# Hybrid decoder layer on one core: rotary decode scores with the queries as weights, rotary keys turned in jobs of their own

## The chip, the core and the metric

The kernel runs on one core of one Trainium2 chip. The metric is the device time of one execution in microseconds. The engines named here are TensorE (PE; its weight loads are shown apart as PEld), VectorE (DVE), ScalarE (ACT), GpSimd (POOL) and the DMA queues. PE writes its results to PSUM, and ACT and DVE take them out of there.

## What is computed

One inference step of a layer with two groups of heads, for a prompt of 512 tokens and for 8 decode sequences of one token each, with 4096 cached tokens per sequence. The part around the change is the decode attention of one sequence:

```python
lat = concat([cache_lat[pages], lat_new])          # 4097 x 128, paged
kr  = concat([cache_kr[pages], kr_new])            # 4097 x 32, rotated keys, paged
kv  = (lat @ w_ukv).reshape(n, 8, 64 + 64)
k_nope, v = rms_norm(kv[..., :64], k_nope_g), kv[..., 64:]
sc  = (einsum('qhd,khd->hqk', qn, k_nope)
       + einsum('qhd,kd->hqk', qr, kr)) * ATTN_SCALE
out = einsum('hqk,khd->qhd', softmax(sc), v)
```

The second einsum is the one whose code changes: 8 rotary queries of 32 numbers against 4096 rotary keys of 32 numbers, for each of 8 sequences.

## The kernel before

The kernel runs in stages: loads and modulation, input projection, recurrence, then a decode stage of eight units, then output projection and MLP. A unit `u` does two things interleaved by hand: the decode attention of sequence `u`, and one head of the prompt's attention.

A sequence's 4096 cached tokens are 32 tiles of 128, in 8 groups `g` of 4 tiles `n`. Here "tile (g, n)" is one of them. Per group, PE turns four latent tiles and one block of four rotary key tiles (`transposes`, five transposes into one PSUM buffer of two banks; the code's transposes are recorded under the helper line L891). ACT copies them out twice (L1674 to `turned`, 640 columns wide, and L1675 as the high part `latH`), and POOL makes the low part `latL`. This runs two groups ahead. Then, per tile, PE makes six products of 128x260 (L1292, two halves each of high x high, high x low and low x high). ACT squares their first 512 columns (L1718) and copies out 8 further columns of scores (L1722), and DVE adds the squares by head (L2286).

The rotary scores come with the first tile of each group: the turned key block is the weights, and the 32 columns of `QBD` (the queries of four key tiles as a block diagonal) stream past it (L1288, fp32, so two passes each). ACT copies those 32 columns to `srd` (L1721).

These jobs share three PSUM buffers in strict rotation. `unit_jobs` writes the order of jobs in a unit, one turning job and four tiles per group, `key_job` numbers it over all units, and job `j` uses buffer `j % 3`. `kclaim` lets PE into a buffer when the job three places earlier has been taken out by ACT (`key_free`), and `kfull` lets ACT start when PE has filled it.

The fourth PSUM pair serves the prompt's head, and its work stands at fixed tiles of the unit. Those that matter here: PE turns the head's query and key after tile (0, 0). ACT copies these to SBUF after tile (0, 2) (`head_in`, L1681 and L1683, 512 columns each). PE spreads the score maximum after tile (2, 0) for `u > 0` (`spread_max`, L1242, a product of 8 rows). PE turns probabilities after tiles (3, 3) and (7, 0). After tile (4, 0) PE does the value product of the former sequence (`pv`, L1253, four column strips of 32).

## Time and profile before

| | us |
|---|---|
| median of three executions | 954.38 |
| the three | 950.71, 954.71, 954.38 |
| profiled execution, its time | 952.71 |
| its span, first to last instruction | 950.9 |
| PE busy in the span | 925.4 |
| DVE, ACT, POOL busy | 636.7, 517.1, 183.4 |
| decode stage, first to last tile product | 182.2 to 482.6 |

A row of a timeline gives the start in us from the span's beginning, the length, engine, line, operation, what was written and read, and how many instructions in a row were merged. A length of a PE row runs to the modelled end of the last matmul; matmuls overlap, so what one costs is read from the distance between starts.

### The profile page before, as it was taken

Reading aid. Unit: us, or ns where it says so; the run is one execution under the profiler, and the core shown is the slowest. Engines: PE = TensorE matmul, PEld = TensorE weight load, DVE = VectorE, ACT = ScalarE, POOL = GpSimd, SP = SyncE. Lnnn points to the kernel's source line nnn. Section 1 sums busy time; section 2 is a strip of 40 time slices with the busy share of each in tenths; the row PEclk is TensorE's granted clock in tenths of the full one; section 3 lists DMA queues with packets and bytes.
Section 4 is the critical chain, followed back from the end, with each engine's and each line's share of the span. In section 5 each row is a group of like instructions: output and inputs, shape, how many; then the busy total and the mean of one; then the engine's idle time right before and its main releaser. Section 6 shows DMA issues by size and latency. Waiting matters only on the chain.

```text
span 950.9 us, 20276 instructions
## 1 busy us (share of the span) xinstructions
PE 925.4 (97%) x7880; PEld 864.1 (91%) x7880; DVE 636.7 (67%) x1240; ACT 517.1 (54%) x1152; POOL 183.4 (19%) x163
## 2 busy tenths in 40 slices
PE   5899999999999999999999999999999999999998
PEld 3588876799999999999899999999999999999997
DVE  2793378488888888888854577777777777713121
ACT  2414845699889889889853344444444442312111
POOL 0032322323433334333420300000010001000000
PEclk9899999999999999999999999999999999999999
DMA  9986732400221203202131523333333332742202
GB/s 341 334 271 222 222 133 89 157 2 23 91 83 52 90 24 111 90 23 90 45 90 34 116 50 97 99 97 96 93 88 88 88 88 61 187 122 62 65 4 90
DMA packets 106802, 100.14 MB, mean 105 GB/s; under 512 B 7127, under 2 KB 95455, under 8 KB 104638
## 3 DMA queue, kind: packets, MB, share of 16 engines
q1 hardware_dynamic: 102934, 77.91, 28.2%
q0 software_dynamic: 3456, 20.97, 6.2%
q8 instruction: 49, 0.80, 0.3%
q10 hardware_dynamic: 340, 0.27, 0.1%
q14 instruction: 23, 0.19, 0.1%
HBM read 96.41 MB, written 2.94 MB: 104 GB/s over the span
## 4 chain that ended last, share of the span: by engine, by line
PE 88%; DVE 6%; ACT 2%; DMA 2%; issue 1%; SPq 0%; POOL 0%; DVEq 0%; ACTq 0%; POOLq 0%
PE ps L896 51%; PE ps L1292 20%; PE ps L891 7%; PE ps L929 2%; PE ps L1253 2%; PE ps L1189 2%; DMA RW<-w_ada 2%; PE ps L1068 1%; PE ps L902 1%; PE ps L1288 1%; DVE RB L2008 1%; PE ps L1215 1%; DVE input_low L1941 1%; DVE up_weights_low L2383 0%; DVE small L1982 0%
## 5 line engine op out<-in xcount | busy, mean ns | idle before, releaser
L896 PE MATMUL ps<-normed_high,up_weights_high 128*128 128x260 f32 x704 | 142.5, 284 | 0.5 <-DVE normed_low L2404 0.5
L896 PE MATMUL ps<-normed_high,up_weights_low 128*128 128x260 f32 x704 | 142.4, 284 | 0.0
L896 PE MATMUL ps<-normed_low,up_weights_high 128*128 128x260 f32 x704 | 142.1, 284 | 0.0
L1799 ACT ACTIVATE up_weights_high<-RW 128x1024 fp32r<-128x1024 f32 x44 | 46.6, 1060 | 128.1 <-PE ps L896 128.1
L842 POOL TENSOR_TENSOR latents_low<-RB,latents_high 128x512 fp32r<-128x512 f32 x64 | 82.8, 1294 | 163.7 <-ACT latents_high L1675 163.5
L1292 PE MATMUL ps<-key_weights_high,latents_high 128*128 128x260 f32 x512 | 113.3, 302 | 0.1
L896 PEld LDWEIGHTS ps<-normed_high,up_weights_high 128*128 128x128 f32 x704 | 109.0, 189 | 1.1 <-DVE normed_low L2404 1.0
L896 PEld LDWEIGHTS ps<-normed_high,up_weights_low 128*128 128x128 f32 x704 | 109.0, 189 | 0.0
L896 PEld LDWEIGHTS ps<-normed_low,up_weights_high 128*128 128x128 f32 x704 | 108.7, 189 | 0.0
L1292 PE MATMUL ps<-key_weights_high,latents_low 128*128 128x260 f32 x512 | 103.1, 283 | 0.0
L1292 PE MATMUL ps<-key_weights_low,latents_high 128*128 128x260 f32 x512 | 103.1, 283 | 0.0
L1292 PEld LDWEIGHTS ps<-key_weights_high,latents_high 128*128 128x128 f32 x512 | 78.8, 189 | 3.3 <-issue 1.4
L1292 PEld LDWEIGHTS ps<-key_weights_high,latents_low 128*128 128x128 f32 x512 | 79.1, 189 | 0.0
L1292 PEld LDWEIGHTS ps<-key_weights_low,latents_high 128*128 128x128 f32 x512 | 78.5, 188 | 0.0
L2383 DVE TENSOR_TENSOR up_weights_low<-RW,up_weights_high 128x1024 fp32r<-128x1024 f32 x44 | 54.9, 1250 | 35.0 <-ACT up_weights_high L1799 30.5
L896 PE MATMUL ps<-hidden_high,down_weights_high 128*128 128x260 f32 x352 | 71.5, 284 | 1.3 <-issue 1.3
L883 POOL COPY UT<-RW 128x10 f32 x44 | 24.7, 561 | 243.6 <-ACT RW L1822 243.6
L896 PE MATMUL ps<-hidden_high,down_weights_low 128*128 128x260 f32 x352 | 70.8, 282 | 0.0
L896 PE MATMUL ps<-hidden_low,down_weights_high 128*128 128x260 f32 x352 | 70.7, 282 | 0.0
L2286 DVE TENSOR_REDUCE FS<-kvT 128x8 f32<-128x512 f32 x86 | 58.4, 679 | 14.5 <-ACT kvT L1718 14.0
L2286 DVE TENSOR_REDUCE FS<-qrot 128x8 f32<-128x512 f32 x85 | 57.8, 680 | 11.3 <-ACT qrot L1718 10.5
L2286 DVE TENSOR_REDUCE FS<-krT 128x8 f32<-128x512 f32 x85 | 57.8, 679 | 10.2 <-ACT krT L1718 9.9
(350 smaller groups left out, 2084.4 us busy)
## 6 DMA issues: line engine op xcount, KB each, us to landing
RW<-w_ada SPq DMA_DIRECT2D x24, 1024.0 KB, 6.5
RW<-w_up SPq DMA_DIRECT2D x44, 512.0 KB, 5.2
RW<-w_down SPq DMA_DIRECT2D x8, 1408.0 KB, 7.2
RW<-w_in SPq DMA_DIRECT2D x11, 512.0 KB, 6.1
RB<-w_o SPq DMA_DIRECT2D x8, 512.0 KB, 4.4
RB<-x_prompt SPq DMA_DIRECT2D x2, 1024.0 KB, 12.1
o_y_p<-RB SPq DMA_DIRECT2D x4, 448.0 KB
cst<-consts SPq DMA_DIRECT2D x1, 844.5 KB, 9.3
```

The source lines that it names most:

```text
L842: nc.gpsimd.tensor_tensor(latL[:, r, :], turned[:, r, 0:4 * P], latH[:, r, :].bitcast(F32), ALU.subtract).then_inc(s_lo, 1)
L883: nc.gpsimd.tensor_copy(UT[:, bass.ds(FT * g + 2 * i + e, 1), :], UU[e][:, g, NP:UW]).then_inc(s_ut, 1)
L891: return nc.tensor.transpose(out, in_, ident[0:n, 0:n])
L896: last = mm(ps[j % 4][rows[0]:rows[1], h, 0:H], lhsT, src[:, h * H:(h + 1) * H], start=start, stop=stop)
L902: mm(scratch, ones, cst[:, 0:2 * P], start=True, stop=True)
L929: last = mm(flat(j)[32 * g:32 * g + 32, 0:256], cT[:, k, :], ring[:, q if n < 2 else q % 2, kk, 256 * g:256 * g + 256], start=(k == 0), st ...
L1189: last = mm(bank(name)[:, at:at + w], headq[0:QK, P * n:P * n + P], headk[0:QK, 0:w], start=True, stop=True)
L1253: last = mm(bank("pv")[r:r + GROUP, 0:KV], snd_all[e][0:rows, HEADS * n:HEADS * n + GROUP], lat[e][:, n, :] if n < KTILES else new_lat, st ...
L1292: last = mm(kslot(j)[:, h, 0:KWW], a[:, r, P * n:P * n + P], b[:, e, h, :], start=(i == 0), stop=(i == 2))
L1799: A(wuH[:, KT * g:KT * g + KT, :], wup[:, c, KT * g:KT * g + KT, :], ACT.Copy).then_inc(s_whi, 1)
L2286: V.tensor_reduce(ssd[e][:, HEADS * c:HEADS * c + HEADS], sqd[(KTILES * u + c) % 3].rearrange("p (m d) -> p m d", d=NOPE), AX.X, ADD).then ...
L2383: V.tensor_tensor(wuL[:, KT * g:KT * g + KT, :], wup[:, c, KT * g:KT * g + KT, :], wuH[:, KT * g:KT * g + KT, :].bitcast(F32), SUB).then_i ...
```

## The change

The products of rotary keys and queries change sides. The block-diagonal queries become the weights, 32 columns wide, and the turned keys stream past, 128 columns at a time. One call of `rope_products` does four blocks of four key tiles, one in each strip of 32 PSUM partitions, which is half a sequence. The keys are no longer turned with the latents: two new jobs per unit, `r`, turn four blocks each, after the turning job of groups 1 and 5, and ACT copies them to `kr_turned`. The products stand at tiles (2, 1) and (6, 1). ACT copies the 128 columns of scores to `rope_scores`, and at tiles (4, 1) and (7, 1) PE turns them back, so that keys lie on partitions again, and ACT copies them to `srd`. A turning job of latents has four transposes, its first copy is 512 columns wide, and the 8 products at the first tiles of the groups and their copies are gone. A unit has 42 jobs where it had 40, in the same rotation over three buffers.

```diff
 NG = 8
 GT = [4] * NG
-UNIT = NG + KTILES
+ROPE_AT = (1, 5)
+ROPE_PRODUCTS_AT = ((2, 1), (6, 1))
+ROPE_TURNED_AT = ((4, 1), (7, 1))
+UNIT = NG + KTILES + len(ROPE_AT)
...
     for g in range(NG):
         order.append(("t", g + 2) if g + 2 < NG else ("tn", g + 2 - NG))
+        if g in ROPE_AT:
+            order.append(("r", ROPE_AT.index(g)))
         order += [("k", 4 * g + n) for n in range(GT[g])]
...
                 if g == 0:
-                    pe.wait_ge(s_krc[e], 8 * (u + 2 - e))
                     pe.wait_ge(s_lat[0][e], 8 * (u + 2 - e))
...
                 for n in range(GT[g]):
-                    tr(kflat(j)[:, P * n:P * n + P], lat[e][:, 4 * g + n, :], P)
-                tr(kflat(j)[:, 512:512 + P], kr_[e][:, 4 * g:4 * g + 4, :].rearrange("p c d -> p (c d)"), P).then_inc(key_full[j % 3], 1)
+                    last = tr(kflat(j)[:, P * n:P * n + P], lat[e][:, 4 * g + n, :], P)
+                last.then_inc(key_full[j % 3], 1)
+
+            def turn_rope_keys(u, r):
+
+                j, e = key_job(u, "r", r), u % 2
+                kclaim(j)
+                if r == 0:
+                    pe.wait_ge(s_krc[e], 8 * (u + 2 - e))
+                for n in range(4):
+                    c = 16 * r + 4 * n
+                    last = tr(kflat(j)[:, P * n:P * n + P], kr_[e][:, c:c + 4, :].rearrange("p c d -> p (c d)"), P)
+                last.then_inc(key_full[j % 3], 1)
+
+            def rope_products(u, r, j):
+
+                kfree(pe, key_job(u, "r", r))
+                for n in range(4):
+                    mm(kslot(j)[GROUP * n:GROUP * n + GROUP, 0, KWW:KWW + P], QBD[:, u, :, :].rearrange("p c h -> p (c h)"), kr_turned[:, n, :], start=True, stop=True)
+
+            def turn_rope_scores(u, r, j):
+
+                g, n = ROPE_PRODUCTS_AT[r]
+                kfree(pe, key_job(u, "k", 4 * g + n))
+                tr(kslot(j)[:, 1, KWW:KWW + P], rope_scores, P)
...
+                    if g in ROPE_AT:
+                        turn_rope_keys(u, ROPE_AT.index(g))
                     kfree(pe, key_job(u, "t", g))
...
                         kclaim(j)
-                        if n == 0:
-
-                            mm(kslot(j)[:, 0, KWW:KWW + 4 * HEADS], turned[:, r, 4 * P:5 * P], QBD[:, u, :, :], start=True, stop=True)
+                        if (g, n) in ROPE_PRODUCTS_AT:
+                            rope_products(u, ROPE_PRODUCTS_AT.index((g, n)), j)
+                        if (g, n) in ROPE_TURNED_AT:
+                            turn_rope_scores(u, ROPE_TURNED_AT.index((g, n)), j)
...
-                A(turned[:, r, :], kflat(j)[:, 0:5 * P], ACT.Copy).then_inc(s_tT, 1)
+                A(turned[:, r, :], kflat(j)[:, 0:4 * P], ACT.Copy).then_inc(s_tT, 1)
...
+                    if g in ROPE_AT:
+                        j = key_job(u, "r", ROPE_AT.index(g))
+                        kfull(act, j)
+                        A(kr_turned[:, :, :].rearrange("p g n -> p (g n)"), kflat(j)[:, 0:4 * P], ACT.Copy).then_inc(key_free[j % 3], 1)
...
-                        if n == 0:
-                            w = HEADS * GT[g]
-                            A(srd[u % 2][:, HEADS * c:HEADS * c + w], kflat(j)[:, KWW:KWW + w], ACT.Copy)
+                        if (g, n) in ROPE_PRODUCTS_AT:
+                            A(rope_scores, kslot(j)[:, 0, KWW:KWW + P], ACT.Copy)
+                        if (g, n) in ROPE_TURNED_AT:
+                            r = ROPE_TURNED_AT.index((g, n))
+                            A(srd[u % 2][:, P * r:P * r + P], kslot(j)[:, 1, KWW:KWW + P], ACT.Copy)
```

The rest of the diff moves the SBUF places of `lat`, `kr_`, `turned`, `rope_scores` and `kr_turned`.

How the order of instructions changes is shown at three places of unit 1; the other units repeat them.

PE before, from tile (0, 3) to the start of tile (1, 1). The names ps0 to ps2 are the three rotating PSUM buffers; ps3 is the head's pair. L891 is a transpose, L1292 a tile product, L1288 the rotary product, L1189 the head's scores:

```order
L1292 MATMUL ps1<-key_weights_high_51,latents_high_49 128x260 x2
L1292 MATMUL ps1<-key_weights_low_52,latents_high_49 128x260 x2
L1292 MATMUL ps1<-key_weights_high_51,latents_low_50 128x260 x2
L891 MATMUL ps2<-cst,RW 128x128 x5
L1288 MATMUL ps0<-QBD,RB 128x32
L1292 MATMUL ps0<-key_weights_high_51,latents_high_49 128x260 x2
L1292 MATMUL ps0<-key_weights_low_52,latents_high_49 128x260 x2
L1292 MATMUL ps0<-key_weights_high_51,latents_low_50 128x260 x2
L891 MATMUL ps3<-cst,FS 8x128
L1189 MATMUL ps3<-sq 128x384
L1189 MATMUL ps3<-sq 128x128
L1292 MATMUL ps1<-key_weights_high_51,latents_high_49 128x260 x2
```

PE after, the same place (the transposes' line is now L899, the tile products' L1325, the head's scores' L1197):

```order
L1325 MATMUL ps0<-key_weights_high_51,latents_high_49 128x260 x2
L1325 MATMUL ps0<-key_weights_low_52,latents_high_49 128x260 x2
L1325 MATMUL ps0<-key_weights_high_51,latents_low_50 128x260 x2
L899 MATMUL ps1<-cst,RW 128x128 x4
L899 MATMUL ps2<-cst,RW 128x128 x4
L1325 MATMUL ps0<-key_weights_high_51,latents_high_49 128x260 x2
L1325 MATMUL ps0<-key_weights_low_52,latents_high_49 128x260 x2
L1325 MATMUL ps0<-key_weights_high_51,latents_low_50 128x260 x2
L899 MATMUL ps3<-cst,FS 8x128
L1197 MATMUL ps3<-sq 128x384
L1197 MATMUL ps3<-sq 128x128
L1325 MATMUL ps1<-key_weights_high_51,latents_high_49 128x260 x2
```

Before, the buffer of tile (0, 3) was claimed again by tile (1, 1), after a turning job, a whole tile and the head's scores; now it is claimed by tile (1, 0), after two turning jobs.

ACT before, from tile (0, 2) to the copies of the next turning job (L1718 and L1722 take a tile out, L1681 and L1683 are `head_in`, L1674 and L1675 copy the turning job):

```order
L1718 ACTIVATE qrot<-ps0 128x512
L1722 ACTIVATE RB<-ps0 128x8
L1681 ACTIVATE sq<-ps3,small 96x512
L1683 ACTIVATE sq<-ps3 64x512
L1718 ACTIVATE krT<-ps1 128x512
L1722 ACTIVATE RB<-ps1 128x8
L1674 ACTIVATE RB<-ps2 128x640
L1675 ACTIVATE latents_high_49<-ps2 128x512
```

ACT after, the same place (lines L1755 and L1761, L1714 and L1716, L1707 and L1708, and L1748 for the copy of the job `r`):

```order
L1755 ACTIVATE qrot<-ps2 128x512
L1761 ACTIVATE RB<-ps2 128x8
L1714 ACTIVATE sq<-ps3,small 96x512
L1716 ACTIVATE sq<-ps3 64x512
L1755 ACTIVATE krT<-ps0 128x512
L1761 ACTIVATE RB<-ps0 128x8
L1707 ACTIVATE RB<-ps1 128x512
L1708 ACTIVATE latents_high_49<-ps1 128x512
L1748 ACTIVATE RW<-ps2 128x512
```

The two copies of `head_in` stand between tiles (0, 2) and (0, 3) in both; one copy of 512 columns has come behind the turning job.

PE before, from the end of tile (2, 0) to tile (2, 1) (L1242 is `spread_max`):

```order
L1292 MATMUL ps2<-key_weights_high_51,latents_low_50 128x260 x2
L1242 MATMUL ps3<-small,cst 128x8
L1292 MATMUL ps0<-key_weights_high_51,latents_high_49 128x260 x2
L1292 MATMUL ps0<-key_weights_low_52,latents_high_49 128x260 x2
L1292 MATMUL ps0<-key_weights_high_51,latents_low_50 128x260 x2
```

PE after, the same place (L1250 is `spread_max`, L1293 `rope_products`):

```order
L1325 MATMUL ps2<-key_weights_high_51,latents_low_50 128x260 x2
L1250 MATMUL ps3<-small,cst 128x8
L1293 MATMUL ps0<-RW,QBD 32x128 x4
L1325 MATMUL ps0<-key_weights_high_51,latents_high_49 128x260 x2
L1325 MATMUL ps0<-key_weights_low_52,latents_high_49 128x260 x2
L1325 MATMUL ps0<-key_weights_high_51,latents_low_50 128x260 x2
```

The four strip products have come between `spread_max` and the tile; at (6, 1) they stand between two tiles.

## Rows read from the trace of the kernel before

**Rows 1.** Stretches: us, busy of PE, PEld, DVE, ACT, POOL, granted clock, DMA share, GB/s

```profile
294.70:332.60 37.90, 37.90 (x361) 35.98 (x360) 31.95 (x69) 33.83 (x104) 13.48 (x11) 1.00 0.20 71
...
496.10:502.90 6.80, 6.80 (x39) 6.15 (x38) 1.39 (x3) 2.22 (x4) 0.00 (x0) 0.50 0.27 76
```

**Rows 2.** Who waited for whom, 182 to 482 us: total, times, longest

```profile
PE ps L891 <- DVE RW L2257: 0.6, 1, 0.6
...
PEld ps L1292 <- ACT latents_high L1675: 0.3, 1, 0.3
```

**Rows 3.** Timeline of PE in unit 3, from the end of tile (0, 3) to tile (1, 0)

```profile
298.46 0.40 PE L1292 MATMUL ps<-key_weights_high,latents_low 128*128 128x260 f32 x2
298.70 0.71 PE L891 MATMUL ps<-cst,RW 128*128 128x128 f32 x5
299.24 0.31 PE L1288 MATMUL ps<-QBD,RB 128*128 128x32 f32 x2
...
299.70 0.40 PE L1292 MATMUL ps<-key_weights_low,latents_high 128*128 128x260 f32 x2
```

**Rows 4.** Timeline of PE in unit 3, transposes ahead of tile (7, 1)

```profile
328.31 0.38 PE L891 MATMUL ps<-cst,RW 128*128 128x128 f32 x2
...
328.77 0.40 PE L1292 MATMUL ps<-key_weights_low,latents_high 128*128 128x260 f32 x2
```

**Rows 5.** Timeline of PE in unit 3, around the product of 8 rows ahead of tile (2, 1)

```profile
304.58 0.40 PE L1292 MATMUL ps<-key_weights_high,latents_low 128*128 128x260 f32 x2
304.91 0.38 PE L1242 MATMUL ps<-small,cst 8*128 8x8 f32 x2
...
305.57 0.41 PE L1292 MATMUL ps<-key_weights_low,latents_high 128*128 128x260 f32 x2
```

**Rows 6.** Timeline of PE in unit 3, the value product in column strips and what follows

```profile
314.58 1.96 PE L1253 MATMUL ps<-RW,RB 128*32 128x128 f32 x64
316.47 0.40 PE L1253 MATMUL ps<-newrow,RB 8*32 8x128 f32 x2
316.80 0.50 PE L1292 MATMUL ps<-key_weights_high,latents_high 128*128 128x260 f32 x2
```

**Rows 7.** Timeline of ACT in unit 3, from tile (0, 2) to tile (0, 3)

```profile
298.24 0.60 ACT L1718 ACTIVATE krT<-ps 128x512 f32<-128x512 f32 x1
...
298.79 0.77 ACT L1681 ACTIVATE sq<-ps,small 96x512 f32<-96x512 f32 x1
299.45 0.58 ACT L1683 ACTIVATE sq<-ps 64x512 f32<-64x512 f32 x1
...
300.41 0.17 ACT L1722 ACTIVATE RB<-ps 128x8 f32<-128x8 f32 x1
```

**Rows 8.** Timeline of ACT and PE in unit 7, tile (5, 2) waiting for its buffer

```profile
473.33 0.63 ACT L1675 ACTIVATE latents_high<-ps 128x512 fp32r<-128x512 f32 x1
...
474.01 0.51 PE L1292 MATMUL ps<-key_weights_high,latents_high 128*128 128x260 f32 x2
...
474.36 0.41 PE L1292 MATMUL ps<-key_weights_low,latents_high 128*128 128x260 f32 x2
```

**Rows 9.** Timeline of PE and ACT in unit 3, tile (4, 3) to tile (5, 0)

```profile
318.82 0.41 PE L1292 MATMUL ps<-key_weights_high,latents_low 128*128 128x260 f32 x2
...
319.81 0.17 ACT L1722 ACTIVATE RB<-ps 128x8 f32<-128x8 f32 x1
319.87 0.71 ACT L1674 ACTIVATE RB<-ps 128x640 f32<-128x640 f32 x1
...
320.46 0.61 ACT L1675 ACTIVATE latents_high<-ps 128x512 fp32r<-128x512 f32 x1
...
320.93 0.63 ACT L1718 ACTIVATE krT<-ps 128x512 f32<-128x512 f32 x1
```

**Rows 10.** Timeline of DVE and PE in unit 3, probabilities turned after tile (3, 3)

```profile
312.04 0.29 DVE L2257 TENSOR_SCALAR RW<-RW,prep 128x128 f32<-128x128 f32 x1
...
312.45 0.93 PE L891 MATMUL ps<-cst,RW 128*128 128x128 f32 x7
```

More of the change, by code:

```diff
@@ L378, in build @@
         wv = RB[:, 3636:3636 + HEADS * VD].rearrange("p (h d) -> p h d", h=HEADS)
-        turned = RB[:, 9040:9040 + 3 * 5 * P].rearrange("p (g n) -> p g n", g=3)
+        turned = RB[:, 9040:9040 + 3 * 4 * P].rearrange("p (g n) -> p g n", g=3)
+        rope_scores = RB[:, 9040 + 3 * 4 * P:9040 + 3 * 4 * P + P]
         kwH, kwL = parts_at("key_weights", [P, 2, 2, KWW], rb_at + 4 * 6256)
@@ L423, in build @@
         woR = [RB[:, n:n + KT * P].rearrange("p (k n) -> p k n", k=KT) for n in (4176, 5200, 6256)]
-        n_lat = ALLT * P
-        n_kr = 36 * ROPE
-        lat = [RW[:, e * n_lat:e * n_lat + KTILES * P].rearrange("p (c d) -> p c d", c=KTILES) for e in (1, 0)]
-        kr_ = [RW[:, 2 * n_lat + e * n_kr:2 * n_lat + (e + 1) * n_kr].rearrange("p (c d) -> p c d", c=36) for e in range(2)]
+        n_lat = KTILES * P
+        n_kr = PAGES * ROPE
+        lat = [RW[:, e * n_lat:(e + 1) * n_lat].rearrange("p (c d) -> p c d", c=KTILES) for e in (1, 0)]
+        kr_ = [RW[:, 2 * n_lat + e * n_kr:2 * n_lat + (e + 1) * n_kr].rearrange("p (c d) -> p c d", c=PAGES) for e in range(2)]
+        kr_turned = RW[:, 2 * (n_lat + n_kr):2 * (n_lat + n_kr) + 4 * P].rearrange("p (g n) -> p g n", g=4)
+        assert 2 * (n_lat + n_kr) + 4 * P <= 10752
         sb("hidden_tail", [P, max(8, (rb_at + 4 * 2 * FT * T - nc.sbuf_base) // 4)])
@@ L816, in cached_keys @@
             def cached_keys(e, s):
-                fetch(kr_[e][:, 0:PAGES, :], ck, row_of[:, s:s + 1], s_krc[e])
+                fetch(kr_[e][:, :, :], ck, row_of[:, s:s + 1], s_krc[e])
             def cached_latents(e, s):
@@ L841, in low_latents @@
                 r = (NG * u + g) % 3
-                nc.gpsimd.tensor_tensor(latL[:, r, :], turned[:, r, 0:4 * P], latH[:, r, :].bitcast(F32), ALU.subtract).then_inc(s_lo, 1)
+                nc.gpsimd.tensor_tensor(latL[:, r, :], turned[:, r, :], latH[:, r, :].bitcast(F32), ALU.subtract).then_inc(s_lo, 1)
             def recurrent_low(k):
```

## Prediction, made before the changed kernel was run

> **What bounds the kernel now.** The change touches the decode stage alone, so I read that stage and not the averages. First the table of stretches, for one unit: PE is busy in 37.90 of 37.90 us, ACT in 33.83, DVE in 31.95, at a granted clock of 1.00 [rows 1]. Then the waits of the stage, to see whether PE's busy time hides pauses: in 300 us PE waited 0.6 us once for DVE and 0.3 us once for ACT, both in unit 7 [rows 2]. So PE sets the pace, and whatever is added to or taken from its stream in units 1 to 6 shows in the end one to one. It also means that PE has no slack in which a new wait could vanish. Last the timelines of PE and ACT, start to start, because lengths of matmul rows overlap.
>
> **The change part by part.** All sums are for one unit, with unit 3 as the example.
>
> *What PE loses.* From the start of the five transposes to the second pair of the next tile's products (the low weights) it is 299.70 - 298.70 = 1.00 us with the rotary product in between [rows 3]. Without such a product, two transposes and the first pair take 328.77 - 328.31 = 0.46 [rows 4]. A transpose is (0.71 - 0.38) / 3 = 0.11, from the lengths of five and of two [rows 3, 4]. Five transposes without the product would be 0.46 + 3 x 0.11 = 0.79, so the product costs 0.21. Eight per unit: -1.68. The key transposes stay the same in number (8 single ones become two jobs of 4): 0.
>
> *What PE gains.* Four strips of 32 columns run side by side: 64 records of the value product, 16 passes of four, take 316.47 - 314.58 = 1.89 us, 0.12 a pass of four, about what one transpose takes [rows 6]. But PE pauses where the shape of the array changes. The trace of before has no four strips alone between tiles, so I bound them by the nearest rows. The small product of 8 rows (two passes, shape changed before and after) moves the low-weights pair of the tile behind it to 305.57 - 304.58 = 0.99 after the last pair before it, against two pair distances of 0.24 (298.70 - 298.46) without: 0.51 [rows 3, 5]. The end of the value product, also two passes, takes 316.80 - 316.47 = 0.33 from one change of shape to the next [rows 6]. Four strips start some 0.02 after each other, so I take 0.51 + 0.03 = 0.54 for the block at (6, 1), and 0.33 + 0.02 = 0.35 at (2, 1), where the 8-row product has just changed the shape; bounds are 0.24 (two passes, no change of shape) and 0.54 for either. Together +0.89. Two transposes of scores: +0.22, of which nothing is hidden. Sum on PE: -1.68 + 0.89 + 0.22 = **-0.57**.
>
> The Trainium skill, page "TensorEngine Tiling (Array Packing)", section "Performance Considerations", recommends this very edit: where the streamed side is 32 wide, swap stationary and streamed operand and tile the columns four ways, for up to four times the speed. By it the products would cost 1.68 / 4 = 0.42 and not 0.89, and the sum on PE would be -1.04 and not -0.57.
>
> *ACT.* The first copy of a turning job gets 128 columns narrower: a 640-wide one takes 320.46 - 319.87 = 0.59, a 512-wide one 320.93 - 320.46 = 0.47 [rows 9], so 8 x 0.12 = 0.96 goes, and two copies of 512 bring 0.94. Eight small score copies go and four of 128 columns come; at most 0.2 is added in either direction. By total ACT stays below PE. What matters is when it lets go of buffers.
>
> *The new wait in group 1.* Jobs take three PSUM buffers in turn. The extra job `r` stands behind the turning job, so tile (1, 0) now claims the buffer of tile (0, 3), with two short jobs in between; before, a whole tile and the head's scores also lay in between, as the order shows. And ACT takes tile (0, 3) out late. It starts tile (0, 2) at once (298.24), then copies the head's query and key (298.79 and 299.45), and lets go of (0, 3) at 300.41 + 0.17 = 300.58 [rows 7]. That is 2.12 us after the start of PE's last pair of that tile, 298.46 [rows 3]. When PE has really been held by a buffer, it started 0.05 after the release (473.33 + 0.63 to 474.01) and its low-weights pair came 0.40 after the release [rows 8]. So the low-weights pair of (1, 0) comes 2.12 + 0.40 = 2.52 after 298.46. Unhindered it would be 0.24 + 0.46 + 6 x 0.11 = 1.36. **The wait is 1.16 us.** The distance 2.12 doesn't shrink when PE gets faster in group 0, because the head copies start behind tile (0, 2), which ACT takes as soon as PE ends it. Behind the waiting instruction all later tiles of the unit queue on PE, and ACT and DVE wait for those in turn; PE had no wait in units 1 to 6 that could give the time back [rows 2].
>
> *The new wait in group 5.* The same rotation, but no copies in front: (4, 3) is let go at 319.81 + 0.17 = 319.98, 1.16 after PE's 318.82 [rows 9]; 1.16 + 0.40 = 1.56 against 1.36, a wait of 0.20. Then tile (5, 1) claims the buffer of the turning job. Its copies end 0.12 sooner than 320.46 + 0.61, at 320.95, and (5, 1) has its low-weights pair at 321.35, while three pairs after that of (5, 0) it would be 318.82 + 1.56 + 0.72 = 321.10: 0.25 more. Together +0.45 (bounds 0 and 0.7, from a release 0.25 later or earlier).
>
> *Hidden.* The wait for the fetched keys moves from the head of `transposes` to group 1, later than before, and POOL's queue has the same instructions in the same order: 0. After tile (3, 3) PE turns probabilities that DVE ends at 312.33; the fourth of the transposes from 312.45 on needs that, and starts at 312.78, so 0.45 is free and 0.33 of it is used up, since group 3 loses a transpose and a rotary product (0.11 + 0.21) [rows 10]. If that cover failed, it would cost up to 0.33 a unit.
>
> *Sum.* -0.57 + 1.16 + 0.45 = **+1.04 per unit**, 8.3 for eight. Unit 0 has no 8-row product at (2, 1), so its block costs 0.54: +0.2. In unit 7 PE already waits for DVE and ACT [rows 2], so 0.3 of its relief can't be cashed. Total +8.8 us on the profiled execution's 952.71 (its span is 950.9): 961.5. The median of the runs shown is 1.7 above the profiled execution, which would make it 963.2. I take **962**.
>
> **The rivals.**
>
> *Buffers keep up (faster).* If ACT let go of (0, 3) within 1.36 - 0.40 = 0.96 us of PE's last pair, neither wait would exist and PE's own -0.57 would count: 8 x -0.57 + 0.2 = -4.4, 948.3 on the profiled execution and 950 against the median. That 0.96 is the point from which it decides. For it: ACT is idle in a tenth of the unit [rows 1]. Against it: those idle times lie elsewhere, and 2.12 is more than twice the limit [rows 3, 7]; even (4, 3), with nothing in front, has 1.16.
>
> *About no change.* The change of shape costs nothing, so that the products take four passes of four strips, 4 x 0.12 = 0.48 a unit, PE's sum is -1.68 + 0.48 + 0.22 = -0.98, and group 5 has no wait: +0.18 a unit, +1.4 in all, 954 on the profiled execution; with group 5's wait it would be +0.63 a unit, 958. The rule of the Trainium skill's page "TensorEngine Tiling (Array Packing)", cited above, points this way. For it: strips do run at 0.12 a pass of four [rows 6]. Against it: the pauses around the 8-row product [rows 5].
>
> *Slower still.* The cover at (3, 3) fails, +2.6 in all, 964; or the granted clock drops once more. It stood at 0.50, that is 1.2 GHz, for 6.8 us after the end of the decode stage [rows 1], in which half the work is lost: 3.4 us a time, 965. Against it: the clock stood at 1.00 all through unit 3, with its 1.96 us of strips [rows 1, 6].
>
> That the change doesn't do what it says is out: the order shows the blocks of four strips and the two extra jobs.
>
> **How the numbers follow.** The forecast has 0.70, buffers keep up 0.07, about no change 0.14, slower still 0.09. Half a per cent, 4.8 us, is about what a measurement of this kernel can tell from no change; against 954.38 the forecast lies 7.6 above, and 0.05 of its 0.70 (smaller waits in both groups) falls inside 4.8. So faster is 0.07, same 0.14 + 0.05 = 0.19, slower 0.65 + 0.09 = 0.74. The forecast's own bounds are the strips at 0.24 each instead of 0.89 together (-3.3), group 5 between 0 and 0.7 (-3.6, +2), and the median's distance of 1.7. With part of the case of about no change and of the slower one in it, the range is 956 to 967.
>
> **What would show it.** In the profile after: PE waits named for ACT at tile (1, 0), eight of about 0.9 to 1.2 us between the transposes and the first pair; smaller ones at (5, 0) and (5, 1); a unit of about 38.9 us instead of 37.9; the four strips 0.5 us longer at (6, 1) than a plain pair distance; ACT with more idle time in groups 1 and 5, waiting for PE. The prediction falls if PE shows no wait at (1, 0), or if the units get shorter.

## Result and profile after

| | before | after |
|---|---|---|
| median, us | 953.67 (4 executions) | 960.65 (4 executions) |
| lowest to highest | 950.71 to 954.71 | 959.62 to 962.74 |
| profiled execution, its time | 952.71 | 962.74 |
| its span | 950.9 | 960.9 |
| decode stage, first to last tile product | 299.96 | 309.52 |

The changed kernel is slower: 1.0086 times the time of before, 95% interval 1.0068 to 1.0104. The prediction was 962.0.

The page of the profile after. First the shares of the chain that ended last, by engine (before, PE had 88% of it and ACT 2%), then the group of tile products (line, operation, busy time, mean ns, idle time before it and its releaser, that is, what ended the idle time):

```profile
PE 82%; ACT 7%; DVE 5%; DMA 2%; issue 2%; SPq 0%; POOL 0%; DVEq 0%; ACTq 0%; POOLq 0%
...
L1325 PE MATMUL ps<-key_weights_high,latents_high 128*128 128x260 f32 x512 | 114.7, 305 | 8.7 <-ACT RB L1761 8.5
```

The waits in the stretch from 180 to 495 us of the kernel after, which answer to [rows 2] (total, times, longest):

```profile
PEld ps L1325 <- ACT RB L1761: 10.9, 15, 1.2
...
PE ps L1325 <- ACT RB L1761: 8.5, 9, 1.0
```

Before, no row of PE names ACT. The row of 0.3 us in [rows 2] is one of PE's weight loads, and the same view has another, of unit 0:

```profile
PEld ps L1292 <- ACT RB L1722: 0.9, 1, 0.9
```

In units 1 to 6 no row of either names ACT. Now PE waits 8.5 us, and the row names L1761, ACT's last copy out of a tile. Eight of the nine waits are at tile (1, 0), 0.93 to 1.04 each; the ninth is at (5, 0) of unit 7. The stretches of the kernel after, which answer to [rows 1]: a whole unit's length, from tile (1, 0) of unit 3 to tile (1, 0) of unit 4, and two stretches of low clock on either side of the decode stage:

```profile
305.92:344.85 38.93, 37.86 (x361) 34.87 (x362) 32.41 (x69) 33.87 (x102) 13.30 (x11) 1.00 0.20 68
...
167.50:170.90 3.40, 3.40 (x4) 0.94 (x4) 1.51 (x3) 1.46 (x5) 3.11 (x3) 0.50 1.01 414
508.80:512.20 3.40, 3.40 (x18) 3.28 (x17) 1.32 (x2) 2.22 (x4) 0.00 (x0) 0.50 0.18 52
```

The unit takes 38.93 us where it took 37.90, and PE is idle in 1.07 of it, of which 1.04 stands in one place, ahead of tile (1, 0) of unit 4. The same place of unit 3 lies just ahead of this stretch. The timelines of PE and ACT there, tile (0, 3) to tile (1, 0) of unit 3, answer to [rows 3] and [rows 7]:

```profile
303.62 0.40 PE L1325 MATMUL ps<-key_weights_high,latents_low 128*128 128x260 f32 x2
303.87 1.04 PE L899 MATMUL ps<-cst,RW 128*128 128x128 f32 x8
305.92 0.48 PE L1325 MATMUL ps<-key_weights_high,latents_high 128*128 128x260 f32 x2 [1.01 <-ACT RB L1761]
306.23 0.40 PE L1325 MATMUL ps<-key_weights_low,latents_high 128*128 128x260 f32 x2
...
303.45 0.60 ACT L1755 ACTIVATE krT<-ps 128x512 f32<-128x512 f32 x1
...
303.98 0.78 ACT L1714 ACTIVATE sq<-ps,small 96x512 f32<-96x512 f32 x1
304.64 0.59 ACT L1716 ACTIVATE sq<-ps 64x512 f32<-64x512 f32 x1
...
305.59 0.18 ACT L1761 ACTIVATE RB<-ps 128x8 f32<-128x8 f32 x1
```

PE ends tile (0, 3) with the pair at 303.62, turns eight blocks, and stands. ACT is in the two copies of the head (303.98 and 304.64) and lets go of the buffer of (0, 3) at 305.59 + 0.18 = 305.77. PE starts 0.15 later. From 303.62 to the low-weights pair at 306.23 it is 2.61, where it was 1.24 before [rows 3].

Group 5 of unit 3, which answers to [rows 9]:

```profile
324.77 0.41 PE L1325 MATMUL ps<-key_weights_high,latents_low 128*128 128x260 f32 x2
325.01 1.04 PE L899 MATMUL ps<-cst,RW 128*128 128x128 f32 x8
326.08 0.48 PE L1325 MATMUL ps<-key_weights_high,latents_high 128*128 128x260 f32 x2
326.40 0.40 PE L1325 MATMUL ps<-key_weights_low,latents_high 128*128 128x260 f32 x2
...
326.97 0.51 PE L1325 MATMUL ps<-key_weights_high,latents_high 128*128 128x260 f32 x2
...
325.77 0.17 ACT L1761 ACTIVATE RB<-ps 128x8 f32<-128x8 f32 x1
...
326.30 0.62 ACT L1708 ACTIVATE latents_high<-ps 128x512 fp32r<-128x512 f32 x1
```

Tile (5, 0) starts 0.14 after its buffer is let go (325.94), tile (5, 1) 0.05 after the end of ACT's second latent copy (326.92). Neither pause has a releaser in PE's rows, since PE's modelled end covers it; it is seen from start to start. The row of the weight loads does name it for tile (5, 0):

```profile
326.05 0.30 PEld L1325 LDWEIGHTS ps<-key_weights_high,latents_high 128*128 128x128 f32 x2 [0.24 <-ACT RB L1761]
```

The two blocks of four strips, (2, 1) and (6, 1), which answer to [rows 5, 6]:

```profile
310.77 0.40 PE L1325 MATMUL ps<-key_weights_high,latents_low 128*128 128x260 f32 x2
311.10 0.38 PE L1250 MATMUL ps<-small,cst 8*128 8x8 f32 x2
311.41 0.43 PE L1293 MATMUL ps<-RW,QBD 128*32 128x128 f32 x8
311.77 0.50 PE L1325 MATMUL ps<-key_weights_high,latents_high 128*128 128x260 f32 x2
312.11 0.40 PE L1325 MATMUL ps<-key_weights_low,latents_high 128*128 128x260 f32 x2
...
330.61 0.40 PE L1325 MATMUL ps<-key_weights_high,latents_low 128*128 128x260 f32 x2
330.94 0.43 PE L1293 MATMUL ps<-RW,QBD 128*32 128x128 f32 x8
331.30 0.50 PE L1325 MATMUL ps<-key_weights_high,latents_high 128*128 128x260 f32 x2
331.64 0.40 PE L1325 MATMUL ps<-key_weights_low,latents_high 128*128 128x260 f32 x2
```

At (6, 1) the low-weights pair comes 1.03 after the last pair before it, against 0.48 without: 0.55. At (2, 1) it is 1.34 against the 0.99 of before [rows 5]: 0.35.

**Where the time went.** I compare the distance from one tile's low-weights pair to the next tile's, before and after, at each tile of unit 3 (us, from (g, n) to the tile behind it; what isn't listed differs by at most 0.03):

| boundary behind | after minus before | what it is |
|---|---|---|
| (0, 3) | +1.36 | 0.11 for eight transposes instead of five and a product, 1.25 of wait |
| (1, 3), (2, 3), (3, 3), (5, 3), (6, 3), (7, 3) | -0.33 each, -1.98 | a transpose and a rotary product less |
| (2, 0) | +0.35 | strips |
| (4, 0) | +0.07 | transpose of scores |
| (4, 3) | +0.38 | 0.11 as above, 0.27 of wait |
| (5, 0) | +0.20 | wait |
| (6, 0) | +0.55 | strips |
| (7, 0) | +0.11 | transpose of scores |
| sum | **+1.04** | PE's own work -0.68, waits +1.72 |

The 0.11 is read in three of the experiments (e2, e3, e4), where a job `r` stands behind (2, 3) and nothing waits there (0.11 to 0.12). Over the eight units the sums are 1.19, 1.04, 1.07, 1.04, 1.09, 0.98, 1.06 and 2.09: together 9.56, the stage's own growth. Outside of the stage the two profiled executions differ by half-clock stretches that lie in other places: after begins its stage 1.86 later, behind the one at 167.50, and its rest is 1.4 shorter, with 3.4 us of half clock at 508.80 where before has 6.8 [rows 1].

The profiled executions of the experiments below show how much this is worth. From the start of the last tile product to the end of the span it is 468.6 and 468.8 us in the two that have 6.8 us of half clock some 15 us behind the stage (before, e8), 467.2 in the four that have 3.4 us there (after, e2, e6, e9), and 465.3 to 465.7 in the eight that have none there. e3 is one of these; its stretch behind the stage has a granted clock of 1.00 throughout:

```profile
483.20:550.00 66.80, 64.12 (x574) 60.42 (x574) 34.70 (x74) 25.59 (x40) 12.00 (x7) 1.00 0.41 101
```

So up to 3 us between two profiled executions lie behind the part that was changed, and a difference of that size is judged by the stage.

### The profile page after: what moved, and what is told of

It is laid out like the page before. It is cut to its first block, busy times and chain, and to the rows that moved or that the text cites. A ratio compares the mean times of both kernels' runs of the same rounds, so it can differ in the third digit from the quotient of the medians.

```text
span 960.9 us, 20332 instructions
## 1 busy us (share of the span) xinstructions
PE 926.9 (96%) x7896; PEld 855.5 (89%) x7896; DVE 641.0 (67%) x1240; ACT 517.6 (54%) x1136; POOL 181.6 (19%) x163
## 4 chain that ended last, share of the span: by engine, by line
PE 82%; ACT 7%; DVE 5%; DMA 2%; issue 2%; SPq 0%; POOL 0%; DVEq 0%; ACTq 0%; POOLq 0%
PE ps L904 51%; PE ps L1325 15%; PE ps L899 5%; DMA RW<-w_ada 2%; PE ps L937 2%; PE ps L1261 2%; PE ps L1197 2%; PE ps L1076 1%; DVE FS L2325 1%; PE ps L910 1%; ACT krT L1755 1%; ACT kvT L1755 1%; ACT qrot L1755 1%; PE ps L1223 1%; DVE input_low L1980 1%
## 5 line engine op out<-in xcount | busy, mean ns | idle before, releaser
L1325 PE MATMUL ps<-key_weights_high,latents_high 128*128 128x260 f32 x512 | 114.7, 305 | 8.7 <-ACT RB L1761 8.5
L1325 PE MATMUL ps<-key_weights_low,latents_high 128*128 128x260 f32 x512 | 103.2, 283 | 0.0
L1325 PE MATMUL ps<-key_weights_high,latents_low 128*128 128x260 f32 x512 | 103.1, 283 | 0.0
L1325 PEld LDWEIGHTS ps<-key_weights_high,latents_high 128*128 128x128 f32 x512 | 79.0, 190 | 17.2 <-ACT RB L1761 10.9
L1325 PEld LDWEIGHTS ps<-key_weights_high,latents_low 128*128 128x128 f32 x512 | 79.1, 189 | 0.0
L1325 PEld LDWEIGHTS ps<-key_weights_low,latents_high 128*128 128x128 f32 x512 | 78.6, 188 | 0.0
L891 POOL COPY UT<-RW 128x10 f32 x44 | 24.6, 560 | 243.6 <-ACT RW L1861 243.6
```

The source lines that it names most:

```text
L891: nc.gpsimd.tensor_copy(UT[:, bass.ds(FT * g + 2 * i + e, 1), :], UU[e][:, g, NP:UW]).then_inc(s_ut, 1)
L1325: last = mm(kslot(j)[:, h, 0:KWW], a[:, r, P * n:P * n + P], b[:, e, h, :], start=(i == 0), stop=(i == 2))
```

## Experiments

All are compared with the kernel before on the same chip; the medians of before were 952.3 to 952.7. The unit named in each reading is unit 3. The last column is the growth of the decode stage in the profiled execution; in all of these runs the median's distance from before lies 0.5 to 1.8 below that of the stage.

| run | edit | median, us | ratio to before, 95% interval | stage, us |
|---|---|---|---|---|
| e6 | each block of strips done twice | 963.39 | 1.0118, 1.0096 to 1.0141 | +12.53 |
| e7 | before, without the rotary product | 942.65 | 0.9904, 0.9875 to 0.9933 | -8.04 |
| e8 | after, head copies one tile later | 955.05 | 1.0032, 1.0013 to 1.0050 | +4.31 |
| e1 | after, jobs `r` at groups 0 and 5 | 953.52 | 1.0008, 0.9994 to 1.0022 | +1.89 |
| e2 | groups 1 and 3 | 960.40 | 1.0093, 1.0062 to 1.0125 | +9.11 |
| e3 | groups 0 and 3 | 952.05 | 0.9993, 0.9979 to 1.0007 | +1.27 |
| e4 | e3, second strips behind the value product | 952.05 | 0.9997, 0.9983 to 1.0011 | +1.19 |
| e5 | jobs `r` ahead of (3, 3) and (4, 1) | 952.87 | 1.0009, 0.9995 to 1.0023 | +1.98 |
| e9 | e4's places, head copies later | 957.35 | 1.0061, 1.0042 to 1.0080 | +5.56 |
| e10 | jobs `r` at (0, 0) and (4, 1), head copies later | 955.23 | 1.0036, 1.0022 to 1.0050 | +4.72 |
| e11 | e10, PE's head steps later too | 950.42 | 0.9980, 0.9966 to 0.9993 | -0.54 |
| e12 | e8, PE's head steps later too | 963.45 | 1.0108, 1.0090 to 1.0126 | +12.52 |

### Is the wait at (1, 0) the head copies on ACT? (e8)

```diff
-                        if (g, n) == (0, 2):
+                        if (g, n) == (0, 3):
                             head_in(u, "qt", headq, QK)
-                        if (g, n) == (0, 2):
+                        if (g, n) == (0, 3):
                             head_in(u, "kt", headk, NOPE)
```

> The changed kernel with ACT's two copies of the head's query and key moved from behind tile (0, 2) to behind tile (0, 3). Theory: the buffer of (0, 3) is let go 1.1 us earlier and the wait at (1, 0) shrinks from 1.2 to 0.2, but the latents' copies come 1.1 later, so the head's scores and tile (1, 1) wait instead: about 0.6 us a unit are won, -4.5 us against the changed kernel, 956. Rival (the third buffer alone, not ACT's order, makes the wait): 960.5.

The median, 955.05, is near the 956 expected. The boundary behind (0, 3) falls from +1.36 to +0.38, the same +0.38 as group 5 has with no copies in front. So 0.98 of the wait is the head copies standing before the release of (0, 3), as the rows above suggested. In exchange the next boundary has +0.34. The timelines of e8, ACT's second head copy and PE's two head steps (L899 and L1197):

```profile
301.57 0.59 ACT L1716 ACTIVATE sq<-ps 64x512 f32<-64x512 f32 x1
...
301.96 0.27 PE L899 MATMUL ps<-cst,FS 128*8 128x128 f32 x1
302.30 1.10 PE L1197 MATMUL ps<-sq 96*128 96x384 f32 x4
```

PE's head scores start 0.14 after the copy they read ends (302.16), and 0.34 behind the step before, where the two stand 0.11 apart when nothing holds them.

### What do the strips cost, passes or change of shape? (e6)

```diff
-                for n in range(4):
+                for n in (0, 1, 2, 3) * 2:
                     mm(kslot(j)[GROUP * n:GROUP * n + GROUP, 0, KWW:KWW + P], ...
```

> The changed kernel with each block of four strip products made twice in a row into the same place. Theory (what a block costs is mostly the two changes of shape, and a pass of four strips 0.12): two passes more per block, 4 x 0.12 = 0.48 a unit, +3.8 us against the changed kernel, 964.5. Rival (the strips themselves cost 0.35 to 0.54 a block): +7 us, 968.

The timeline of PE in e6 at (6, 1) of unit 3:

```profile
329.49 0.40 PE L1325 MATMUL ps<-key_weights_high,latents_low 128*128 128x260 f32 x2
329.82 0.65 PE L1293 MATMUL ps<-RW,QBD 128*32 128x128 f32 x16
...
330.74 0.40 PE L1325 MATMUL ps<-key_weights_low,latents_high 128*128 128x260 f32 x2
```

The distance is 1.25 where it was 1.03, and at (2, 1) it is 0.22 longer too. So four strips of two passes cost 0.22, 0.11 a pass of four, and the rest of 0.55 and 0.35 is what a block costs beyond its passes: 0.33 and 0.13. I read that rest as the change of shape; the runs show that it isn't the passes and that it is smaller behind another narrow product. The stage is 2.97 us longer than that of the changed kernel, nearer to the theory's 3.8 than to the rival's 7.

The Trainium skill, page "TensorEngine Tiling (Array Packing)", gives this swap, with the columns tiled four ways, in its section "Performance Considerations" and up to four times the speed in its section "Theoretical Speedup". For the passes alone the runs agree: two blocks are 0.44 a unit against eight products at 0.21, 1.68. With what a block costs beyond its passes it is 0.90 against 1.68, not twice as fast.

### How much of the rotary product's time can PE cash at all? (e7)

In the kernel before, the rotary product, its copy and its addition are taken out:

```diff
-                        if n == 0:
-                            mm(kslot(j)[:, 0, KWW:KWW + 4 * HEADS], turned[:, r, 4 * P:5 * P], QBD[:, u, :, :], start=True, stop=True)
...
-                        if n == 0:
-                            w = HEADS * GT[g]
-                            A(srd[u % 2][:, HEADS * c:HEADS * c + w], kflat(j)[:, KWW:KWW + w], ACT.Copy)
```

> The kernel before without the product of rotary keys and queries at the first tile of each group, without ACT's copy of its 32 columns, and without adding these scores, so the decode scores lack the rotary part; the keys are still turned. Theory (the product costs PE 0.21 each, and PE sets the pace): 64 x 0.21 = 13.4 us below the time before if all of it can be cashed, 939; 1 to 2 us less where PE then meets ACT's copies in group 5. Rival (a product with 32 columns costs only its own streaming, a quarter of a tile product's 0.12 for each of two passes): -4 us.

Each of the eight boundaries that lost the product is 0.21 to 0.23 shorter: the price in the prediction was right. But the stage is only 8.04 us shorter, where 64 products at 0.21 are 13.4, and the median, 942.65, lies above the 940 to 941 that the theory allowed. New waits stand behind (1, 0) with +0.21, (5, 1) with +0.18 and (6, 1) with +0.21. The timelines of e7 at two of these:

```profile
297.19 0.59 ACT L1680 ACTIVATE sq<-ps 64x512 f32<-64x512 f32 x1
...
297.92 1.10 PE L1189 MATMUL ps<-sq 96*128 96x384 f32 x4
...
317.50 0.62 ACT L1672 ACTIVATE latents_high<-ps 128x512 fp32r<-128x512 f32 x1
...
318.17 0.51 PE L1289 MATMUL ps<-key_weights_high,latents_high 128*128 128x260 f32 x2
```

Here too PE starts 0.14 and 0.05 after the end of the copy. Before, the head scores started at 300.29, 0.26 after the same copy's end at 300.03 [rows 7], so PE had about 0.12 us to gain there before it met the copy. At (5, 2) and (6, 2) it had started 0.20 and 0.19 after the second latent copy, where e7 has 0.05: 0.15 and 0.14. This holds with no extra job and no strips, so it is no fault of the change's places: PE was busy all the time before, and ACT's copies ended shortly before PE needed them.

### Other places for the jobs (e1 to e5)

```diff
-ROPE_AT = (1, 5)
+ROPE_AT = (0, 5)
```

> The first rotary turning job stands at group 0 in place of group 1; all else as in the changed kernel. Theory (the wait of tile (1, 0) for the buffer that ACT holds behind its head copies is the loss): at group 0 the job stands behind the head's mix, where tile (0, 0) claims a buffer that has been free for 1.8 us, so the wait of 1.2 to 1.36 us a unit goes; ACT's copy of 0.47 in group 0 brings back at most 0.2. About -9 us against the changed kernel, 951 to 953, about the time before. Rival (the strips and their changes of shape are the loss): nothing moves, 960.

```diff
-ROPE_AT = (1, 5)
+ROPE_AT = (1, 3)
```

> The second rotary turning job stands at group 3 in place of group 5. Theory: tile (3, 0) then claims a buffer that ACT has let go during the head's scores, so the 0.45 to 0.57 us a unit of group 5 go and the 1.2 of group 1 stay: -3.6 to -4.5 us against the changed kernel, 956 to 957. Rival (only group 1 counts, or the strips do): 960.

```diff
-ROPE_AT = (1, 5)
+ROPE_AT = (0, 3)
```

> Both turning jobs moved, to groups 0 and 3. Theory: both waits go and PE's own relief of 0.57 us a unit is left, less about 0.2 in group 0 and about 0.3 in units 0 and 7 each: 3 to 4.5 us below the time before, 949 to 951. Rival (the strips are the loss): 960.

e4 is e3 with two more tables, e5 takes the places by tile and puts the first strips directly behind the value product, in the buffer of the second job:

```diff
-ROPE_PRODUCTS_AT = ((2, 1), (6, 1))
-ROPE_TURNED_AT = ((4, 1), (7, 1))
+ROPE_PRODUCTS_AT = ((2, 1), (4, 1))
+ROPE_TURNED_AT = ((3, 2), (7, 1))
```

> As the former, and the second block of strip products stands at tile (4, 1), right behind the value product's own change of shape, in place of (6, 1); the scores are turned at (3, 2) and (7, 1). Theory (a block costs 0.54 alone and 0.35 behind another change of shape): 0.19 us a unit less than the former, -1.4 us, 948 to 949. Rival (the place of a block doesn't matter): the same time as the former.

```diff
-ROPE_AT = (1, 5)
-ROPE_PRODUCTS_AT = ((2, 1), (6, 1))
-ROPE_TURNED_AT = ((4, 1), (7, 1))
+ROPE_AT = ((3, 3), (4, 1))
+ROPE_PRODUCTS_AT = (None, (6, 1))
+ROPE_TURNED_AT = ((4, 3), (7, 1))
```

> The turning jobs stand where ACT waits for others: the first between tiles (3, 2) and (3, 3), where ACT waits for DVE's sums, the second behind the value product, ahead of tile (4, 1); the first block of strips goes into the second job's buffer, right behind the value product, its scores are turned back at (4, 3), the second block stays at (6, 1). Theory (a rotary copy of 0.47 makes PE wait wherever ACT has no idle time, and costs nothing where it has): only about 0.2 us a unit of waiting stays, at (5, 2), where a faster PE meets the latents' copies; PE's -0.57 + 0.2 = -0.35 a unit, about 3 us below the time before and 2.5 below the form with the jobs at groups 0 and 3. Rival (the waits come with two more jobs in a rotation over three buffers, wherever they stand): the same as the form at groups 0 and 3, 952.

e1 is 0.5 us above its 951 to 953 and confirms its theory: without the job between (0, 3) and (1, 0) the big wait is gone, and the stage is 7.7 us shorter than in the changed kernel. The other four missed, all on the slow side; by their times alone the rivals of e2, e4 and e5 came nearer. Boundaries of unit 3 that tell why (after or experiment minus before):

| behind | after | e1 | e2 | e3 | e4 | e5 |
|---|---|---|---|---|---|---|
| (0, 3) | +1.36 | -0.24 | +1.37 | -0.25 | -0.24 | -0.30 |
| (1, 0) | 0 | +0.30 | 0 | +0.29 | +0.30 | +0.30 |
| (3, 0) | 0 | 0 | +0.28 | +0.29 | +0.28 | 0 |
| (4, 3) and (5, 0) | +0.58 | +0.58 | -0.33 | -0.33 | -0.33 | -0.25 |
| (5, 1) | 0 | 0 | +0.17 | +0.17 | +0.17 | +0.26 |
| (6, 1) | 0 | 0 | 0 | 0 | +0.20 | 0 |
| unit | +1.04 | +0.18 | +1.16 | +0.14 | +0.22 | +0.18 |

e2 takes group 5's waits away and finds the same amount at (3, 0) and (5, 1). e4 has its second strips at 0.37 instead of 0.55, as meant, and loses that at (6, 1). e5 has no job in groups 0 to 2 at all, and still waits behind (1, 0). What PE saved in one group it mostly stood for in another, and none of the five beats the kernel before. The medians of e3 and e4 equal it, but the stage of their profiled executions is 1.27 and 1.19 us longer; what makes up for it lies outside the stage.

### Moving what ACT does late (e9 to e12)

I took the +0.29 behind (1, 0) for a wait for the buffer of (0, 3), and so put the head copies behind that tile (the expectations below call them the copies of the latents; the edit moves the head's). e9 has the jobs at (0, 0) and (3, 3), e10 at (0, 0) and (4, 1), both by tile as in e5; the edit of e9:

```diff
-ROPE_AT = (1, 5)
-ROPE_PRODUCTS_AT = ((2, 1), (6, 1))
-ROPE_TURNED_AT = ((4, 1), (7, 1))
+ROPE_AT = ((0, 0), (3, 3))
+ROPE_PRODUCTS_AT = ((2, 1), (4, 1))
+ROPE_TURNED_AT = ((3, 1), (7, 1))
...
-                        if (g, n) == (0, 2):
+                        if (g, n) == (0, 3):
                             head_in(u, "qt", headq, QK)
...
```

> The keys are turned at (0,0) and (3,3), the products follow tiles (2,1) and (4,1), the scores are turned back at (3,1) and (7,1), and the two copies of the latents on ACT follow tile (0,3). Theory (PE waits only where ACT's copies let a buffer go late, and the second of the two head copies is what made tile (1,1) wait in the run with r jobs at groups 0 and 3): that wait of 0.285 us at (1,1) goes, some 0.2 stays where PE meets the latents' copies of group 5, so a unit is 0.3 to 0.4 us shorter than before and the kernel some 2 to 3 us faster than before: 949.5 to 950.5. Rival (ACT is nearly as long as PE in a bare group, so a wait taken away in one place comes back in another): 952, no change.

> The keys are turned at (0,0) and (4,1), the products follow tiles (2,1) and (6,1), the scores are turned back at (4,1) and (7,1), and the two copies of the latents on ACT follow tile (0,3). Theory: as for the other run of this pair, the wait of 0.29 us at (1,1) goes; what stays is about 0.2 at group 5, so 949.5 to 950.5. Rival (the wait comes back elsewhere): 952 to 953, no change.

Both are slower than before, and both theories fell: the boundary behind (1, 0) went to +0.94 in either. The timelines of e3 and of e9 at PE's head scores (L1197, in e9 L1198) show the misreading:

```profile
299.65 0.59 ACT L1716 ACTIVATE sq<-ps 64x512 f32<-64x512 f32 x1
...
300.39 1.10 PE L1197 MATMUL ps<-sq 96*128 96x384 f32 x4
```

```profile
302.69 0.58 ACT L1717 ACTIVATE sq<-ps 64x512 f32<-64x512 f32 x1
...
303.42 1.10 PE L1198 MATMUL ps<-sq 96*128 96x384 f32 x4 [0.29 <-ACT sq L1717]
```

In e3 PE's head scores start 0.15 after the head copy ends (300.24), and so they were waiting for the copy itself, not tile (1, 1) for a buffer. Copying later made this worse. So the last pair of runs moves PE's two head steps one tile later as well, once on e10 and once on e8:

```diff
-                        if (g, n) == (1, 0):
+                        if (g, n) == (1, 1):
                             turn_max(u) if u > 0 else new_token_scores()
-                        if (g, n) == (1, 0):
+                        if (g, n) == (1, 1):
                             head_scores(u, "s20", (2, 0))
```

> As the run with r jobs at (0,0) and (4,1) and the head copies behind (0,3), and now TensorE's two head steps (turning the row maxima and the head scores) follow tile (1,1) instead of (1,0). Theory (in that run TensorE stood 0.9 us a unit before its own head products, which came as early as before while the copies they read came a tile later): the 0.9 us at the boundary from (1,0) to (1,1) goes, which takes 7 us from the stage; a unit is then some 0.4 us shorter than before and unit 7 about 1 us longer: 949.5 to 950.5, 0.2 to 0.3 per cent faster than before. Rival (ACT has no such slack, so the wait comes back at (1,1) or later): 952 to 954.

> The changed kernel (r jobs at groups 1 and 5) with the head copies on ACT behind (0,3) and TensorE's two head steps behind (1,1). Theory (what was left at the head with the copies alone moved was 0.335 us a unit of TensorE standing before its own head products): that goes too, a unit is +0.07 us against before instead of +0.40, and the kernel comes to 952.5 to 953.5, no change against before. Rival (a wait comes back behind (1,1)): 955, as with the copies alone moved.

e12 missed: with 963.45 it is far above its theory and its rival too. The timelines of e12 at tile (1, 1):

```profile
306.39 0.59 ACT L1708 ACTIVATE latents_high<-ps 128x512 fp32r<-128x512 f32 x1
...
307.03 0.51 PE L1325 MATMUL ps<-key_weights_high,latents_high 128*128 128x260 f32 x2 [1.05 <-ACT latents_high L1708]
```

With a job `r` in group 1, tile (1, 1) claims the buffer of the turning job, and ACT reaches that late, behind the head copies. In e8 PE's head steps, 0.98 long, lay over this wait; moved away, they uncovered it. In e11 no job `r` stands in group 1, tile (1, 1) claims the buffer of (0, 3), and nothing waits there. The head scores still start 0.15 after their copy (301.35 after 301.20), and the two boundaries together are +0.23 instead of 0:

```profile
300.62 0.58 ACT L1717 ACTIVATE sq<-ps 64x512 f32<-64x512 f32 x1
...
301.35 1.10 PE L1198 MATMUL ps<-sq 96*128 96x384 f32 x4
```

e11's unit is 0.17 shorter than before, not the 0.4 expected, and its stage 0.54 shorter, unit 7 being 0.47 longer. It is the only version below the kernel before, by 0.2 per cent with an interval that just leaves out 1. The stage accounts for 0.54 of the 2.3 us between the medians, so that the median fell into the range expected is mostly luck. The rest lies outside of the part that was changed; in the profiled execution of e11, as in seven others, the half-clock stretch close behind the stage is missing, but whether that holds for its other executions can't be seen, so that share stays open.

## Why the prediction came out as it did

| term, us per unit | predicted | measured, unit 3 |
|---|---|---|
| products and transposes that go or move | -1.68 | -1.76 |
| strips at (6, 1) and (2, 1) | 0.54 and 0.35 | 0.55 and 0.35 |
| two transposes of scores | +0.22 | +0.18 |
| PE's own sum | -0.57 | -0.68 |
| wait at (1, 0) | +1.16 | +1.25 |
| waits in group 5 | +0.45 | +0.47 |
| unit | +1.04 | +1.04 |
| unit 7 | +1.34 | +2.09 |
| stage | +8.8 | +9.56 |

The time lies in the range, and the wait that decides stands where the prediction put it. That the unit comes out at 1.04 in both columns is luck: PE's own sum was 0.11 too high and the waits 0.11 too low.

- **PE has no slack.** Confirmed: PE's waits show at full length in the unit. The prediction took the 0.3 us in [rows 2] for a wait of PE in the stage; it is one of a weight load, and the 0.9 us of unit 0 was left out. For units 1 to 6 its conclusion stands. What the prediction said too lightly is that ACT has hardly any slack either. It took ACT's idle tenth as lying elsewhere and named a gain of 0.57 a unit for the case that the buffers keep up. e7 shows that even 1.68 of pure relief brings only 1.18 in unit 3, and e3, e4 and e5, which have no large wait left, come out at the time of before, with a stage 1.2 to 2.0 us longer and not 4.4 shorter. So the price of that rival, 948.3 to 950, was wrong, though its chance was small; e11 reaches 950.4 by median, with most of it outside the stage.
- **Strips.** The bounds from the product of 8 rows and the value product's end carried to 0.01. The rule with 0.42 for both blocks described the passes (0.44), and what a block costs beyond them decided.
- **The wait at (1, 0)** stands where the prediction put it, for the engine it named, and e8 takes 0.98 of it away by moving two copies. It was mis-sized by 0.09: ACT's release came 2.15 after PE's last pair instead of 2.12, and PE's low-weights pair 0.46 after it instead of 0.40.
- **Group 5.** The waits came at (5, 0) and (5, 1), 0.27 and 0.20 for 0.20 and 0.25.
- **Cover at (3, 3).** It held: the boundary behind (3, 3) is 0.33 shorter and shows no wait.
- **Unit 7** is the term that failed: +2.09 for +1.34. The prediction let 0.3 of its relief go uncashed and kept the waits of an ordinary unit. In the trace the boundary behind (4, 3) costs 0.74 there instead of 0.38 and that behind (7, 0) 0.43 instead of 0.11, and the unit's end has no turning jobs, so that the relief behind (6, 3) is 0.23 and that behind (7, 3) doesn't exist. Against this, the boundary behind (5, 1) is 0.32 shorter, where before waited [rows 8]. The timelines of ACT, PE and its weight loads after show why the two waits are longer: in this unit ACT makes two kinds of copies more (L1795 and L1801), and they stand ahead of the releases that PE now meets.

```profile
481.95 0.64 ACT L1795 ACTIVATE recurrent_high<-hT 128x520 fp32r<-128x520 f32 x1
...
483.29 0.47 PE L1325 MATMUL ps<-key_weights_high,latents_high 128*128 128x260 f32 x2 [0.40 <-ACT RB L1761]
...
489.85 1.07 ACT L1801 ACTIVATE first_output_weights<-RB 128x1024 fp32r<-128x1024 f32 x1
...
491.52 0.14 PEld L899 LDWEIGHTS ps<-cst,RB 128*128 128x128 f32 x1 [0.33 <-ACT RB L1761]
```

  The first could have been priced from the trace of before, where the same copy stands ahead of the release of (4, 3):

```profile
471.35 0.40 PE L1292 MATMUL ps<-key_weights_high,latents_low 128*128 128x260 f32 x2
...
472.69 0.19 ACT L1722 ACTIVATE RB<-ps 128x8 f32<-128x8 f32 x1
```

  The release comes 472.88 - 471.35 = 1.53 after PE's last pair, where unit 3 has 1.16; by the prediction's own sum that is a wait of 1.53 + 0.40 - 1.36 = 0.57 instead of 0.20.
- **From the profile to the median.** The stage accounts for +9.56, the medians differ by 6.98. The prediction added a distance of 1.7 to the median and rounded down. With one more execution the median of before fell to 953.67, and in the experiments it was 952.3 to 952.7, so most of the 1.7 was scatter. A stage priced 0.8 too low and a median placed too high partly cancel, which is luck again. What half-clock stretches outside of the stage did in the single executions is not in the prediction. They are the nearest account of the 2.6 us that lie between, but only the profiled executions show them, so this stays open.
- The Trainium skill, page "TensorEngine Tiling (Array Packing)", section "PSUM Bottleneck", says that tiling speeds up TensorE but not the emptying of PSUM, which may become the limit. The trace of e7 agrees in direction: with less work on PE, waits of 0.18 to 0.21 for ACT's copies out of PSUM came in three places. The 8.5 us on L1761 are mostly another matter, the place of an extra job, since e1 takes the wait at (1, 0) away by moving that job alone. The remedy that the section of the Trainium skill offers, to let ScalarE and VectorE share the emptying, was not tried here.

## What to carry to other kernels

When the engine that bounds a stage waits for nothing, look at how much later its next engine could be before it does: from the start of a consumer to the end of the copy it reads, and from a claim to the release of its buffer. That distance, here 0.12 to 0.15 us at three places of unit 3, is the most that a saving just ahead of it can bring as long as the copy itself ends no earlier: e7 kept 1.18 of 1.68 us a unit. And price an extra job in a rotation of few buffers by the release that it now meets, which depends on what else the emptying engine does just there, in every unit that differs from the others.

## What was not expected of the hardware

- A product that follows an ACT copy into SBUF started 0.14 to 0.15 us after the copy's end (e3, e7, e8, e9, e11), a claim of a PSUM buffer 0.05 after the second latent copy (after, e7, e12) but 0.14 to 0.15 after the short score copy (after, at (1, 0) and (5, 0)). Pauses of this size often have no releaser in PE's rows, because the modelled ends of matmuls overlap them; they are read from start to start, or in the rows of the weight loads (0.24 at (5, 0)).
- A block of strips costs 0.33 beyond its passes when it stands alone between tiles and 0.13 directly behind another narrow product, with 0.22 for its passes in both places.
- A stretch of 3.4 us at a granted clock of 0.50 close behind the stage went with some 1.6 us more from the stage's last product to the end, and one of 6.8 with some 3 (fourteen profiled executions).
